# The first columns of x issued first and by token tile, and a thirteenth piece of the first quad outside the weight ring

## The chip, the cores and the metric

The kernel runs on one core of one Trainium2 chip. The time is the device time of that core, in microseconds (us); several executions are timed and their median is given. One further execution is taken by the profiler, and all rows below are from it; its times count from the start of its span.

## What is computed

One layer of a streaming encoder over 256 tokens of width 2048, all in float32:

```python
xn = rms_norm(x, norm_mix_g)
proj = xn @ w_in + b_in                       # 2048 -> 4608: q, k, v, u, v_sgu
y_a = sliding_window_sink_attention(q, k, v, attn_sinks)
y_b = chunked_spatial_gating(gelu(u), gelu(v_sgu), norm_v_g, w_spatial, b_spatial)
g_a, g_b = split(sigmoid(xn @ w_gate + b_gate))
h = x + (g_a * (y_a @ w_branch_a) + g_b * (y_b @ w_branch_b)) @ w_out
xn2 = rms_norm(h, norm_ffn_g)
# top-1 group of 4, top-2 of its 8 experts; 32 experts of 2048 -> 256 -> 2048
h = h + hierarchical_moe(xn2, routers, w_e_gate, w_e_up, w_e_down)
return rms_norm(h, norm_final_g)
```

The 32 experts hold 96 matrices of 2 MiB, 201 MB, and the kernel reads all of them.

## The kernel before

**Dense half.** The 256 tokens are two tiles of 128. A weight matrix comes in pieces of 512 rows by 512 columns (1 MiB) into four buffers `raw`. ScalarE rounds each to a high part `whi` (L594), VectorE makes the low part `wlo` (L963), and TensorE multiplies high by high, low by high and high by low (L1477 to L1479). The input itself is turned first: `x0` comes in four slices of 512 columns, x_in[0] to x_in[3], each issued between pieces of `w_in` on SyncE's queue (L427, L431, L408). The two gain vectors are issued ahead of them (L423). `turn_x(k4)` transposes slice k4 (L1495), VectorE multiplies by the gain (L992), ScalarE makes the high part (L620), VectorE the low part (L998). `first_piece` (L1534) is the first product; inside it stand `turn_x(1)` and `turn_x(2)`. ScalarE also sums the squares of x (L602), which needs all four slices.

**Expert half.** Tokens are gathered per expert by one-hot matrices, with room for 32 tokens per expert. Four experts are one quad, and there are eight quads, 0 to 7. Weights come in numbered pieces, 24 to a quad and 1 MiB each. In quad 0 the first 16 pieces are ordered by quarter of the 2048 rows and then by expert: piece 4*k4 + j has gate and up weights of expert j, quarter k4. In quad 1 pieces 4j to 4j+3 are expert j's: two for the first half of the rows and two for the second. The last eight pieces of a quad are the down weights. From piece 48 on, loads are "wide": one DMA of 2 MiB fills pieces n and n+1 (n even). This holds up to the last quad's expert 3.

Pieces live in a ring of 22 places of 8 KB per partition (`RING = 22`, `slot`, in pairs at `pair_kb`). Piece n goes to place n modulo 22. Places become free one after another as the dense half lets go of its buffers, so pieces 0 to 21 are loaded by an order written out by hand (the loop over 17, 12, 13, 10 and what follows). From piece 22 on SyncE runs a plain loop in order of n: it waits until the piece that held the place has been consumed, and issues the load. All loads go out on SyncE's one queue, so a wait for one piece holds all behind it. The releases are counted by TensorE: `gu_used` by the gate and up products (L1788 in quad 0, L1811 later), `d_used` by the first half of a down product and `d_full` by its four parts (L1845).

**Quad 0 on TensorE**, `first_quad_t`: for each quarter k4 a `gather` (L1889) and the four products `gate_up_first(j, k4)`. Quarters 0 and 1 gather from `tiles0`, copies of `resid` that ScalarE lays out contiguously and scaled (L813, `lay_out`), with the one-hot `hot`. Quarters 2 and 3 gather from `resid` itself with a stride of 16 elements, with the scaled one-hot `sel`. VectorE scales each result into `xe` in two halves (L1330); only the second half is signalled to TensorE.

Of the kernel before, what the change touches and what calls it, by code (L numbers as in the profile page):

```python
# [44 lines left out]
WIDE = 2  # L45
LOWEST = -3.0e38
# [20 lines left out]
def build_trunk(nc, a, out):  # L67
# [27 lines left out]
    with ExitStack() as ctx:  # L95
# [37 lines left out]
        tiles0 = [at(f"tiles0{q}", kb, [P, 4, TT, P]) for q, kb in enumerate((184, 194.5))]  # L133
# [123 lines left out]
        g_in, gv_in, spatial_in, sink_in = (sem(n) for n in ("g_in", "gv_in", "spatial_in", "sink_in"))  # L257
# [4 lines left out]
        resid_in, tables_in, br_in = (sem(n) for n in ("resid_in", "tables_in", "br_in"))  # L262
# [91 lines left out]

        def arrived(n):

            return sum((16 - 16 * (m % 2) if is_wide(m) else 16) if m >= 4 * QUAD else 32
                       for m in range(n % RING, n + 1, RING))
# [43 lines left out]
        def _(sp):  # L402
# [18 lines left out]

            for n, gain in enumerate(("norm_mix_g", "norm_ffn_g")):
                sp.dma_start(g_rows[n * KT:(n + 1) * KT, :],  # L423
                             a[gain].rearrange("a (k p) -> (a k) p", p=P)).then_inc(g_in, 16)
            for k in range(ROUND):
                cols = slice(k * COLS, (k + 1) * COLS)
                sp.dma_start(x0[:, :, cols], x_v[:, :, cols]).then_inc(x_in[k], 16)  # L427
                if k == 0:
                    sp.wait_ge(lo_made, 1)
                    for h, landed in enumerate((first_in, raw_in[0])):  # L430
                        sp.dma_start(raw[:, 0, h * KB:(h + 1) * KB].rearrange("p (k n) -> p k n", n=COLS),  # L431
                                     w_in_v[:, 2 * h:2 * h + 2, 0, :]).then_inc(landed, 16)
                else:
                    load_piece(0, k, w_in_v, 4 * k, 0)
# [3 lines left out]
            sp.dma_start(sink_row[:], wide(a["attn_sinks"])).then_inc(sink_in, 16)  # L438
# [3 lines left out]
            sp.dma_start(gv[:], wide(a["norm_v_g"])).then_inc(gv_in, 16)  # L442
# [19 lines left out]
            def load_slot(n):  # L462

                qd, m = divmod(n, PIECES)
                dst = slot[n % RING]
                if is_wide(n):
# [3 lines left out]
                    if is_down(n):  # L470
                        to = bass.AP(ring, ring_at(pair_kb[home]), [[ring_row, P], [D, 2], [1, D]])
                        sp.dma_start(to, wd_wide_v[QUAD * qd + (m - 4 * QUAD) // 2, :, :, :]).then_inc(slot_in[n % RING], 16)
                    else:
                        src = (wg_v, wu_v)[gate_up_homes(qd, m // 4).index(pair_kb[home])]
                        to = bass.AP(ring, ring_at(pair_kb[home]), [[ring_row, P], [FF, KT], [1, FF]])
                        sp.dma_start(to, src[QUAD * qd + m // 4, :, :, :]).then_inc(slot_in[n % RING], 16)
                elif is_down(n):
                    u, v = divmod(m - 4 * QUAD, QUAD if qd < LAST else 2)
                    if qd < LAST:
                        src = wd_v[QUAD * qd + v, :, u, :]  # L480
                        sp.dma_start(dst, src).then_inc(slot_in[n % RING], 16)
                    else:
                        src = wd_v[QUAD * qd:QUAD * qd + QUAD, :, v, u * COLS:(u + 1) * COLS].rearrange("e p n -> p e n")
                        sp.dma_start(dst.rearrange("p (e n) -> p e n", e=QUAD), src).then_inc(slot_in[n % RING], 16)
                elif qd:
                    j, h, u = m // 4, m // 2 % 2, m % 2
                    sp.dma_start(dst.rearrange("p (k f) -> p k f", f=FF),
                                 (wg_v, wu_v)[u][QUAD * qd + j, :, 8 * h:8 * h + 8, :]).then_inc(slot_in[n % RING], 16)
                else:
                    k4, j = divmod(m, 4)  # L490
                    for h, w in enumerate((wg_v, wu_v)):
                        sp.dma_start(dst[:, h * KB:(h + 1) * KB].rearrange("p (k f) -> p k f", f=FF),
                                     w[QUAD * qd + j, :, 4 * k4:4 * k4 + 4, :]).then_inc(slot_in[n % RING], 16)
# [8 lines left out]
            for n in range(1, NC):  # L502
                load_round(D_ROUND0 + n, full(w_out_v, n))
                if n == 1:
# [5 lines left out]
                    sp.dma_start(br[:, 0:NG], wide(a["b_router_group"])).then_inc(br_in, 16)  # L510
                    sp.dma_start(br[:, LG:NR], wide(a["b_router_expert"])).then_inc(br_in, 16)
# [76 lines left out]
        def _(act):  # L588
# [33 lines left out]

            xT_high(0)
# [5 lines left out]
            for k4 in range(1, ROUND):  # L629
                dense_hi(0, k4)  # L630
                xT_high(k4)
                if k4 < ROUND - 1:
                    for k in range(ROUND):
# [176 lines left out]
            def lay_out(q):  # L810

                for t in range(TT):
                    act.activation(tiles0[q][:, :, t, :],  # L813
                                   resid[:, t, :].rearrange("p (d k) -> p k d", k=KT)[:, 4 * q:4 * q + 4, :],
# [4 lines left out]
            lay_out(0)  # L819
            act.wait_ge(lg_full, TT + 1)  # L820
            lay_out(1)
# [135 lines left out]
        def _(dve):  # L957
# [79 lines left out]
            dve.wait_ge(sink_in, 16)  # L1037
# [91 lines left out]
            def rounds_v(n, r, first, last=False):  # L1129
# [9 lines left out]
                if first:  # L1139
                    inverse_mean(1, SGU_W)  # L1140
                    dve.wait_ge(gv_in, 16)
# [122 lines left out]
            dve.wait_ge(br_in, 32)  # L1264
# [210 lines left out]
        def _(pe):  # L1475
# [49 lines left out]
            def first_piece():  # L1525
# [3 lines left out]
                for h, ready in enumerate((first_hi, hi_made)):  # L1529
# [7 lines left out]
                    turn_x(h + 1)  # L1537
                pe.wait_ge(first_lo, 1)
                early_low(0)

# [239 lines left out]
            def gate_up_first(j, k4):  # L1780

                n = gate_up_at(0, j, k4)
                if j == 0:
                    pe.wait_ge(xe_by_dve, k4 + 1)
                pe.wait_ge(slot_in[n % RING], arrived(n))
                w = slot[n % RING].rearrange("p (u k f) -> p u k f", u=2, k=4)
                for c in range(4):
                    mm = pe.matmul(gu_bank(0, j)[c * CAP:(c + 1) * CAP, :], xe[:, 4 * k4 + c, j, :], w[:, :, c, :],  # L1788
# [3 lines left out]
            def gate_up(qd, j, h):  # L1792
# [4 lines left out]
                if j == 0:  # L1797
                    pe.wait_ge(xe_by_dve, 2 * qd + h + 3)
                    pe.wait_ge(xe_by_act, 8 * (qd - 1) + 4 * h + 4)
                n = gate_up_at(qd, j, 2 * h)  # L1800
                if is_wide(n):
                    if h == 0:
                        pe.wait_ge(slot_in[n % RING], arrived(n))
                        pe.wait_ge(slot_in[(n + 2) % RING], arrived(n + 2))
                else:
                    pe.wait_ge(slot_in[n % RING], arrived(n))
                    pe.wait_ge(slot_in[(n + 1) % RING], arrived(n + 1))
                w = pair[n % RING // 2][:].rearrange("p u (k f) -> p u k f", f=FF)
                for i in range(8):
                    c = i % 4  # L1810
                    mm = pe.matmul(gu_bank(qd, j)[c * CAP:(c + 1) * CAP, :], xe[:, 8 * h + i, j, :],  # L1811
                                   wide_columns(qd, j, 8 * h + i) if is_wide(n) else w[:, :, i, :],
# [22 lines left out]
            def down_block(qd, f, b):  # L1835

                for e in range(QUAD):
# [3 lines left out]
                    elif qd == LAST:  # L1841
                        w = slot[down_at(qd, f, b) % RING][:, e * COLS:(e + 1) * COLS]
                    else:
                        w = slot[down_at(qd, f, e) % RING][:, b * COLS:(b + 1) * COLS]
# [6 lines left out]
            def down(qd):  # L1851
                pe.wait_ge(hid_made, QUAD * qd + QUAD)
                for f in range(2):
                    for e in range(QUAD):
                        n = down_at(qd, f, e)
                        if not is_wide(n):
                            pe.wait_ge(slot_in[n % RING], arrived(n))
                        elif f == 0:
                            pe.wait_ge(slot_in[(n + e) % RING], arrived(n + e))
# [7 lines left out]
            def gather(qd, quarters=range(KT // 4)):  # L1867

                for q in quarters:
                    if qd == 0 and q < 2:  # L1870
                        pe.wait_ge(tiles0_made, TT * q + TT)
# [5 lines left out]
                    if q == 2 and qd:  # L1877
                        pe.wait_ge(xe_by_dve, 2 * qd + 3)
# [49 lines left out]
            def scatter(qd, units):  # L1928
                for u in units:
# [8 lines left out]
                    elif u == 0:  # L1938
                        pe.wait_ge(xe_by_dve, 2 * qd + 6)
# [54 lines left out]
            for b in range(NC):  # L1994
                for f in range(2):
                    n = down_at(LAST, f, b)
                    pe.wait_ge(slot_in[n % RING], arrived(n))
# [61 lines left out]
```

## Time and profile before

| | us |
|---|---|
| median of 3 runs | 1005.11 |
| lowest and highest of them | 1004.39, 1005.2 |
| profiled execution, its own time | 1004.42 |
| its span | 1002.7 |
| TensorE busy | 958.0 |
| VectorE busy | 394.4 |
| ScalarE busy | 330.3 |
| moved by DMA | 310.15 MB |

The span is what the profiler saw between the first and the last instruction; 1.7 us of the time lie around it. TensorE's busy time is modelled in its ends, so its large share alone does not say that it sets the pace. An engine that is busy is not always an engine that is waited for: the chain of work that ended last shows which one was.

### The profile page before, as it was taken

To read this page: it belongs to the slowest core of one execution; us is meant where nothing else is said; L and a number is where in the kernel's file an instruction comes from. 1 tells how busy PE (TensorE), PEld (TensorE's weight loads), DVE (VectorE), ACT (ScalarE), POOL (GpSimd) and SP (SyncE) were. 2 spreads that over 40 slices of the span, in tenths; PEclk is the share of its full clock that TensorE was granted. 3 is DMA by queue.
4 is the path that set the end of the run, shared out by engine and by line. 5 is a ranking of instruction groups with operands and counts; after the bars stand their busy time and mean duration, and the time that the engine had idled before them with its cause. 6 is when DMAs were issued, how large, how long until landed. Compare 5 with 4: busy or idle time off the path is not lost.

```text
span 1002.7 us, 12663 instructions
## 1 busy us (share of the span) xinstructions
PE 958.0 (96%) x5156; PEld 672.4 (67%) x5156; DVE 394.4 (39%) x542; ACT 330.3 (33%) x477; POOL 2.7 (0%) x14
## 2 busy tenths in 40 slices
PE   8999999999999999999999999999999897988995
PEld 7888888788888888888788556646464542726341
DVE  5746666665455455556443412120303021120204
ACT  5435554654334333343334311111111110201123
POOL 1000000000000000000000000000000000000000
PEclk9999999999999999999999999999999998989998
DMA  9755445558666566575779999999999999999995
GB/s 322 262 187 193 161 176 199 166 178 268 211 223 234 190 240 205 195 261 197 280 259 386 387 421 422 428 427 427 427 427 427 428 428 426 427 427 428 425 400 197
DMA packets 83729, 310.15 MB, mean 309 GB/s; under 512 B 10408, under 2 KB 11488, under 8 KB 70368
## 3 DMA queue, kind: packets, MB, share of 16 engines
q1 hardware_dynamic: 83680, 309.45, 80.3%
q8 instruction: 36, 0.59, 0.2%
q14 instruction: 13, 0.11, 0.0%
HBM read 307.33 MB, written 2.10 MB: 309 GB/s over the span
## 4 chain that ended last, share of the span: by engine, by line
PE 84%; DMA 12%; ACT 2%; DVE 1%; issue 1%; DVEq 0%; SPq 0%; ACTq 0%
PE bank L1477 16%; PE bank L1479 16%; PE bank L1478 16%; PE bank L1897 9%; PE bank L1811 7%; DMA ring<-in_w_e_up 6%; PE bank L1845 5%; DMA ring<-in_w_e_down 4%; PE bank L1942 4%; PE bank L1831 2%; PE bank L1788 1%; DMA pair<-in_w_e_down 1%; PE bank L1889 1%; PE bank L1547 1%; PE bank L1555 1%; PE bank L1964 1%
## 5 line engine op out<-in xcount | busy, mean ns | idle before, releaser
L963 DVE TENSOR_TENSOR wlo<-raw,whi 128x2048 fp32r<-128x2048 f32 x91 | 208.4, 2291 | 194.4 <-ACT whi L594 194.2
L594 ACT ACTIVATE whi<-raw 128x2048 fp32r<-128x2048 f32 x91 | 174.4, 1917 | 249.8 <-PE bank L1479 245.4
L1477 PE MATMUL bank<-whi,actT_hi 128*128 128x512 f32 x576 | 227.2, 394 | 0.5 <-DVE wlo L963 0.5
L1479 PE MATMUL bank<-wlo,actT_hi 128*128 128x512 f32 x576 | 224.5, 390 | 0.0
L1478 PE MATMUL bank<-whi,actT_lo 128*128 128x512 f32 x576 | 224.3, 389 | 0.0
L1477 PEld LDWEIGHTS bank<-whi,actT_hi 128*128 128x128 f32 x576 | 108.1, 188 | 25.4 <-issue 1.4
L1479 PEld LDWEIGHTS bank<-wlo,actT_hi 128*128 128x128 f32 x576 | 108.1, 188 | 22.8
L1478 PEld LDWEIGHTS bank<-whi,actT_lo 128*128 128x128 f32 x576 | 108.2, 188 | 21.6
L1811 PE MATMUL bank<-ring,xe 128*32 128x512 f32 x736 | 96.2, 664 | 13.5 <-DMA ring<-in_w_e_up 10.2
L1897 PEld LDWEIGHTS bank<-sel,resid 128*128 128x128 f32 x448 | 98.8, 311 | 6.1 <-issue 6.1
L1897 PE MATMUL bank<-sel,resid 128*128 128x128 f32 x448 | 101.1, 384 | 0.0
L1387 DVE TENSOR_TENSOR resid<-bank,resid 128x512 f32<-128x512 f32 x64 | 44.3, 692 | 117.4 <-PE bank L1942 117.4
L843 ACT ACTIVATE gu_rows<-bank 128x512 f32<-128x512 f32 x32 | 19.1, 597 | 174.2 <-PE bank L1811 151.2
L1811 PEld LDWEIGHTS bank<-ring,xe 128*32 128x32 f32 x736 | 23.7, 116 | 70.2 <-issue 68.1
L1942 PE MATMUL bank<-out_rows,selT 128*128 128x512 f32 x128 | 63.2, 615 | 1.5 <-issue 0.8
L1379 DVE TENSOR_TENSOR hid<-bank,s_act 128x64 f32<-128x64 f32 x32 | 7.1, 224 | 125.3 <-ACT s_act L849 125.3
L1942 PEld LDWEIGHTS bank<-out_rows,selT 128*128 128x128 f32 x128 | 20.5, 188 | 44.1 <-issue 44.1
L1831 PEld LDWEIGHTS bank<-fold,gu_rows 128*128 128x128 f32 x256 | 31.5, 192 | 26.2 <-ACT gu_rows L843 21.8
L834 ACT ACTIVATE xe<-bank,gP 128x128 f32<-128x128 f32 x56 | 16.0, 368 | 92.2 <-PE bank L1897 92.2
L1342 DVE TENSOR_TENSOR xe<-bank,gP 128x512 f32<-128x512 f32 x14 | 9.7, 692 | 88.2 <-PE bank L1897 88.2
L1831 PE MATMUL bank<-fold,gu_rows 128*128 128x32 f32 x256 | 32.8, 273 | 9.3 <-ACT gu_rows L843 9.3
L1845 PE MATMUL bank<-ring,hid 128*32 128x512 f32 x320 | 35.4, 593 | 1.0 <-DMA ring<-in_w_e_down 1.0
(239 smaller groups left out, 772.3 us busy)
## 6 DMA issues: line engine op xcount, KB each, us to landing
ring<-in_w_e_up SPq DMA_DIRECT2D x23, 2048.0 KB, 33.2
ring<-in_w_e_gate SPq DMA_DIRECT2D x23, 2048.0 KB, 38.9
ring<-in_w_e_down SPq DMA_DIRECT2D x20, 2048.0 KB, 35.2
raw<-in_w_gate SPq DMA_DIRECT2D x64, 512.0 KB, 4.7
raw<-in_w_in SPq DMA_DIRECT2D x56, 512.0 KB, 4.8
pair<-in_w_e_down SPq DMA_DIRECT2D x24, 1024.0 KB, 14.2
raw<-in_w_out SPq DMA_DIRECT2D x32, 512.0 KB, 4.8
pair<-in_w_e_gate SPq DMA_DIRECT2D x10, 1024.0 KB, 13.7
```

The lines of the kernel that those rows point to most:

```text
L594: return act.activation(whi[slot][:], src, ACT.Copy)
L843: act.activation(gu_rows[j % 2][:], gu_bank(qd, j)[:], ACT.Copy).then_inc(gu_out, 1)
L963: dve.tensor_tensor(wlo[s][:], raw[:, k, :], whi[s][:], ALU.subtract).then_inc(lo_made, 1)
L1387: dve.tensor_tensor(h, bank[dst][:], h, ALU.add).then_inc(added, 1)
L1477: pe.matmul(o, x_hi, w_hi, start=start, stop=False)
L1478: pe.matmul(o, x_lo, w_hi, start=False, stop=False)
L1479: return pe.matmul(o, x_hi, w_lo, start=False, stop=stop)
L1811: mm = pe.matmul(gu_bank(qd, j)[c * CAP:(c + 1) * CAP, :], xe[:, 8 * h + i, j, :], wide_columns(qd, j, 8 * h + i) if is_wide(n) else w[:, ...
L1831: mm = pe.matmul(gu_bank(qd, j)[:, f * CAP:(f + 1) * CAP], gu_rows[j % 2][:, f * P:(f + 1) * P], fold[:], start=True, stop=True)
L1845: mm = pe.matmul(bank[2 + b][e * CAP:(e + 1) * CAP, :], hid[:, e, f * CAP:(f + 1) * CAP], w, start=f == 0, stop=f == 1)
L1897: mm = pe.matmul(bank[6 + q % 2][:, h * P:(h + 1) * P], rows, sel[:, t, :, :].rearrange("p e s -> p (e s)"), start=t == 0, stop=t == TT - 1)
L1942: pe.matmul(bank[dst][:], selT[:, t * P:(t + 1) * P], out_rows[b][:], start=True, stop=True).then_inc(scat_full, 1)
```

## The change

It has two parts, and a few smaller ones that come with them.

1. **Start.** The first 512 columns of x are loaded in two DMAs, one for each token tile. That of tile 0 is the very first issue of SyncE, ahead of the gains; that of tile 1 takes the old place of the slice. TensorE waits for each by itself. `turn_x(2)` moves from inside `first_piece` to behind its low product. ScalarE runs a square root on a scratch element at the start, so that the table for it is loaded there.
2. **Ring.** Piece 12, the thirteenth of quad 0, goes to a buffer of its own, `spare`, of two parts in 184 to 188 and 194.5 to 198.5 KB. SyncE issues it after the loads of pieces up to 22, when the sums of squares and the last router product are done. Pieces 13 to 47 take the place one below their old one; from 48 on the place is the old one. The hand-written order keeps its places and has the numbers behind 12 raised by one. `held_before(n)` finds the last piece that held a place, and SyncE waits for it. In quad 1 the gate and up pieces of one product are no longer in one pair, so the product reads them at two offsets.
3. The space of `spare` was that of `tiles0`. Only quarter 0 is laid out now, at 84 KB; quarter 1 is gathered from `resid` with `sel`, as 2 and 3 are. ScalarE's second laying out is gone.
4. `xe_by_dve` is now signalled for both halves of each quarter in quad 0, and expert 0's product waits for the first half ahead of its first two column groups and for the second half ahead of the other two.
5. Semaphores for small rows are merged into `rows_in`.

```diff
+SPARE = 12
-        tiles0 = [at(f"tiles0{q}", kb, [P, 4, TT, P]) for q, kb in enumerate((184, 194.5))]
+        tiles0 = at("tiles0", 84, [P, 4, TT, P])
+        spare = at("spare", 184, [P, 4 * FF + 21 * P])
...
+        def place_of(n):
+            return (n - 1 if SPARE < n < WIDE * PIECES else n) % RING
+        def place_kb(n):
+            return pair_kb[place_of(n) // 2] + 8 * (place_of(n) % 2)
+        def held_before(n):
+            return max((m for m in range(n) if m != SPARE and place_of(m) == place_of(n)), default=-1)
...
+            sp.dma_start(x0[:, 0, 0:COLS], x_v[:, 0, 0:COLS]).then_inc(x_first, 16)
             for n, gain in enumerate(("norm_mix_g", "norm_ffn_g")):
...
-                sp.dma_start(x0[:, :, cols], x_v[:, :, cols]).then_inc(x_in[k], 16)
+                ts = slice(1 if k == 0 else 0, TT)
+                sp.dma_start(x0[:, ts, cols], x_v[:, ts, cols]).then_inc(x_in[k], 16)
...
-            for k, n in enumerate((17, 12, 13, 10)):
+            for k, n in enumerate((18, 13, 14, 10)):
                 if k == 3:
                     await_used(sp, DENSE - 3)
-                    load_slot(18)
                     load_slot(19)
+                    load_slot(20)
...
-            load_slot(14)
             load_slot(15)
+            load_slot(16)
             await_used(sp, DENSE - 1)
-            for n in (16, 20, 21):
+            for n in (17, 21, 22):
                 load_slot(n)
+            sp.wait_ge(ssq_made, 3 * TT)
+            sp.wait_ge(lg_full, TT + 1)
+            load_slot(SPARE)
-            for n in range(RING, PIECES * NQ):
+            for n in range(RING + 1, PIECES * NQ):
                 if is_wide(n) and n % 2:
                     continue
-                gone = n + 1 - RING if is_wide(n) else n - RING
+                gone = max(held_before(n), held_before(n + 1)) if is_wide(n) else held_before(n)
...
+            act.wait_ge(ident_made, 1)
+            act.activation(table_junk[:], ident[:, 0:1], ACT.Sqrt)
             xT_high(0)
...
-            lay_out(0)
-            act.wait_ge(lg_full, TT + 1)
-            lay_out(1)
+            lay_out()
...
-                    half_quarter(q, 0)
+                    half_quarter(q, 0).then_inc(xe_by_dve, 1)
...
-                pe.wait_ge(x_in[k4], 16)
+                pe.wait_ge(x_in[k4] if k4 else x_first, 16)
                 for t in range(TT):
+                    if k4 == 0 and t == 1:
+                        pe.wait_ge(x_in[0], 16)
...
-                    turn_x(h + 1)
+                    if h == 0:
+                        turn_x(1)
                 pe.wait_ge(first_lo, 1)
                 early_low(0)
+                turn_x(2)
...
                 if j == 0:
-                    pe.wait_ge(xe_by_dve, k4 + 1)
+                    pe.wait_ge(xe_by_dve, 2 * k4 + 1)
...
                 for c in range(4):
+                    if j == 0 and c == 2:
+                        pe.wait_ge(xe_by_dve, 2 * k4 + 2)
...
-                        rows_of = tiles0[q] if q < 2 else resid.rearrange("p t (d k) -> p k t d", k=KT)[:, 4 * q:4 * q + 4, :, :]
-                        to = hot if q < 2 else sel
+                        rows_of = tiles0 if q == 0 else resid.rearrange("p t (d k) -> p k t d", k=KT)[:, 4 * q:4 * q + 4, :, :]
+                        to = hot if q == 0 else sel
```

## Rows read from the trace of the kernel before

**Rows 1.** The page's 40 slices of the span: DMA share in tenths, then GB/s
```profile
DMA  9755445558666566575779999999999999999995
GB/s 322 262 187 193 161 176 199 166 178 268 211 223 234 190 240 205 195 261 197 280 259 386 387 421 422 428 427 427 427 427 427 428 428 426 427 427 428 425 400 197
```

**Rows 2.** The chain that ended last, in order of time: start us, us, what
```profile
762.69 25.93 DMA ring<-in_w_e_up
...
970.90 14.39 DMA pair<-in_w_e_down
```

**Rows 3.** Stretches: length, busy time by engine, granted clock, DMA share, GB/s
```profile
561.00:564.50 3.50, 3.44 (x32) 0.94 (x32) 1.19 (x9) 0.23 (x2) 0.00 (x0) 1.00 0.50 159
562.50:563.00 0.50, 0.50 (x12) 0.13 (x4) 0.00 (x0) 0.00 (x0) 0.00 (x0) 1.00 0.00 0
```

**Rows 4.** Timeline of SyncE's queue, loads of pieces 22, 38, 46, 48, 50, 62
```profile
562.18 0.33 SPq L481 DMA_DIRECT2D pair<-in_w_e_down  x1
...
596.80 0.33 SPq L487 DMA_DIRECT2D pair<-in_w_e_gate  x1
...
620.65 0.33 SPq L481 DMA_DIRECT2D pair<-in_w_e_down  x1
...
622.37 0.33 SPq L476 DMA_DIRECT2D ring<-in_w_e_up  x1
...
629.17 0.33 SPq L476 DMA_DIRECT2D ring<-in_w_e_gate  x1
...
660.25 0.33 SPq L476 DMA_DIRECT2D ring<-in_w_e_gate  x1
```

**Rows 5.** Stretches of the expert half
```profile
564.00:600.00 36.00, 33.87 (x254) 18.40 (x246) 5.85 (x21) 4.53 (x11) 0.00 (x0) 0.95 1.01 421
627.00:628.00 1.00, 1.00 (x11) 0.31 (x13) 0.66 (x3) 0.61 (x2) 0.00 (x0) 1.00 0.96 401
628.00:629.00 1.00, 1.00 (x16) 0.33 (x12) 0.32 (x1) 0.00 (x0) 0.00 (x0) 1.00 1.13 475
628.00:664.00 36.00, 34.56 (x245) 21.67 (x238) 2.38 (x6) 6.75 (x18) 0.00 (x0) 1.00 1.01 428
```

**Rows 6.** The chain: fillers, gathers of quarters 1 and 2; then a stretch
```profile
553.68 3.28 PE bank L1484 x14
...
564.70 2.00 PE bank L1889 x16
...
570.84 3.70 PE bank L1889 x16
...
592.00:596.00 4.00, 4.00 (x28) 1.13 (x24) 0.15 (x1) 0.00 (x0) 0.00 (x0) 0.63 1.01 422
```

**Rows 7.** The start: two steps of the chain, then the timeline
```profile
0.81 0.40 SPq L423
...
1.72 4.50 DMA x<-in_x
...
4.92 0.24 PE L1572 MATMUL bank<-ident,g_rows 32*128 32x32 f32 x1
...
6.27 1.09 PE L1495 MATMUL bank<-ident,x 128*128 128x128 f32 x8 [1.11 <-DMA x<-in_x]
...
7.77 1.23 ACT L620 ACTIVATE actT_hi<-xs 128x512 fp32r<-128x512 f32 x2 [5.68 <-DVE xs L992]
...
8.90 1.04 ACT L626 ACTIVATE whi<-raw 128x1024 fp32r<-128x1024 f32 x1
...
10.08 1.17 PE L1534 MATMUL bank<-whi,actT_hi 128*128 128x512 f32 x4 [1.38 <-ACT whi L626]
...
18.66 1.92 ACT L602 ACTIVATE sq<-x 128x2048 f32<-128x2048 f32 x1 [2.48 <-DMA x<-in_x]
...
22.37 1.14 ACT L620 ACTIVATE actT_hi<-xs 128x512 fp32r<-128x512 f32 x2
...
23.80 2.00 PE L1547 MATMUL bank<-whi,actT_hi 128*128 128x512 f32 x8
```

More of the change, by code:

```diff
@@ L353, in is_wide, with spare_part @@
             return WIDE * PIECES <= n < PIECES * LAST + 4 * (QUAD - 1)
+        def place_of(n):
[4 more added lines that the diff above has]
+            return max((m for m in range(n) if m != SPARE and place_of(m) == place_of(n)), default=-1)
         def arrived(n):
             return sum((16 - 16 * (m % 2) if is_wide(m) else 16) if m >= 4 * QUAD else 32
-                       for m in range(n % RING, n + 1, RING))
+                       for m in range(n + 1) if m != SPARE and place_of(m) == place_of(n))
+        def spare_part(u, c, n):
+            return bass.AP(spare, 21 * P * u + c * FF, [[4 * FF + 21 * P, P], [1, n * FF]])
         def ring_at(kb):
@@ L464, in load_slot @@
                 qd, m = divmod(n, PIECES)
-                dst = slot[n % RING]
+                dst = slot[place_of(n)]
                 if is_wide(n):
@@ L632, in _ @@
                 if k4 < ROUND - 1:
+                    act.wait_ge(x_first, 16)
                     for k in range(ROUND):
@@ L1783, in gate_up_first @@
                 if j == 0:
-                    pe.wait_ge(xe_by_dve, k4 + 1)
-                pe.wait_ge(slot_in[n % RING], arrived(n))
-                w = slot[n % RING].rearrange("p (u k f) -> p u k f", u=2, k=4)
+                    pe.wait_ge(xe_by_dve, 2 * k4 + 1)
+                if n == SPARE:
+                    pe.wait_ge(spare_in, 32)
+                else:
+                    pe.wait_ge(slot_in[place_of(n)], arrived(n))
+                w = slot[place_of(n)].rearrange("p (u k f) -> p u k f", u=2, k=4)
                 for c in range(4):
-                    mm = pe.matmul(gu_bank(0, j)[c * CAP:(c + 1) * CAP, :], xe[:, 4 * k4 + c, j, :], w[:, :, c, :],
+                    if j == 0 and c == 2:
+                        pe.wait_ge(xe_by_dve, 2 * k4 + 2)
+                    mm = pe.matmul(gu_bank(0, j)[c * CAP:(c + 1) * CAP, :], xe[:, 4 * k4 + c, j, :],
+                                   bass.AP(spare, c * FF, [[4 * FF + 21 * P, P], [21 * P, 2], [1, FF]]) if n == SPARE else w[:, :, c, :],
                                    start=k4 == 0, stop=k4 == 3)
@@ L1802, in gate_up @@
                     if h == 0:
-                        pe.wait_ge(slot_in[n % RING], arrived(n))
-                        pe.wait_ge(slot_in[(n + 2) % RING], arrived(n + 2))
-                else:
-                    pe.wait_ge(slot_in[n % RING], arrived(n))
-                    pe.wait_ge(slot_in[(n + 1) % RING], arrived(n + 1))
-                w = pair[n % RING // 2][:].rearrange("p u (k f) -> p u k f", f=FF)
+                        pe.wait_ge(slot_in[place_of(n)], arrived(n))
+                        pe.wait_ge(slot_in[place_of(n + 2)], arrived(n + 2))
+                else:
+                    pe.wait_ge(slot_in[place_of(n)], arrived(n))
+                    pe.wait_ge(slot_in[place_of(n + 1)], arrived(n + 1))
+                low, high = sorted(ring_at(place_kb(n + u)) for u in range(2))
                 for i in range(8):
@@ L1811, in gate_up @@
                     mm = pe.matmul(gu_bank(qd, j)[c * CAP:(c + 1) * CAP, :], xe[:, 8 * h + i, j, :],
-                                   wide_columns(qd, j, 8 * h + i) if is_wide(n) else w[:, :, i, :],
+                                   wide_columns(qd, j, 8 * h + i) if is_wide(n) else bass.AP(ring, low + i * FF, [[ring_row, P], [high - low, 2], [1, FF]]),
                                    start=h == 0 and i < 4, stop=h == 1 and i >= 4)
@@ L1869, in gather @@
                 for q in quarters:
-                    if qd == 0 and q < 2:
-                        pe.wait_ge(tiles0_made, TT * q + TT)
+                    if qd == 0 and q == 0:
+                        pe.wait_ge(tiles0_made, TT)
                     else:
```

60 lines of the change are left out of this document (31 added, 29 removed).

## The prediction, made before the change was run

> **What bounds the kernel now.** I read the slices first [rows 1]: bytes per second vary over the first half, and from about slice 22 on they stand near 427 GB/s to the end, with the DMA share at 9. Then the chain of work that ended last, in order of time [rows 2]: the expert half holds long pieces of pure DMA, four of them from 762.69 to 985, of which the first and the last stand there. So TensorE waits for weights, and the end of the kernel is the end of one stream of expert weights plus a tail that this change does not touch. For such a kernel an edit counts only if it moves the start of the stream, its bytes, or an idle stretch in it. The bytes stay. I therefore looked in the stretches for idle time of the DMA [rows 3, 5]: there is one stretch, 561.0 to 564.5, at 159 GB/s; after it stand 421 and 428, and 427 in the slices that follow [rows 1]. Last I read when SyncE issues the pieces around the change [rows 4] and TensorE's steps that release their slots [rows 6], then the first 24 us [rows 7], which set when everything later begins, because in the dense half TensorE is busy throughout.
>
> **The idle stretch, and what the extra piece gives.** 3.5 us at 159 instead of 421 GB/s lack (421 - 159) x 3.5 = 917 KB, or 2.2 us [rows 3, 5]. Piece 22 is issued at 562.18, when the first expert matmul has freed slot 0 [rows 4]; the stream behind it has the effect of one at full rate from 563.8 (by 564.5 it has moved 0.3 MB, as if it had run 0.7 us at 421). So a restart costs 1.6 us from the issue, and the old stream ended, by the same reckoning, at 563.8 - 2.2 = 561.6. Piece 12 outside the ring waits only for the sum of squares and the last router product. Both are done when TensorE begins its filler products at 553.68 [rows 6], well before 561.6. It is one MiB, 1.049 MB / 421 = 2.5 us, so it covers the hole: it ends at 564.1, and piece 23 takes over without a break. The stream is then 2.2 us ahead. This is the gain that the change has in the ring, and it lasts only if no new hole comes.
>
> **What the shift by one costs.** Piece n behind the spare takes place n - 1, up to n = 47. From n = 48 on (the wide loads of 2 MiB) the place is again n modulo 22. So 47 lies in place 2 and 48/49 in places 4/5: place 3 stays empty for a round, and from 48 on the lead of one piece has turned round. I worked out who held each place before. Pieces 38 to 47 wait for the same predecessors as now. 48/49 wait for piece 28 where they waited for 27: 27 is consumed by the second half of quad 1's expert 0, 28 by the first half of expert 1. 50 to 58 slip by one half step each in the same way. 60/61 wait for piece 40, a down piece, where they waited for 39; their issue moves to that of piece 62, 660.25 [rows 4]. In rows: 48 is issued at 622.37 now and at the time of 629.17 after.
>
> Does the stream still have work until then? From 563.8 pieces 22 to 47 (26 MiB, 27.26 MB) take 27.26 / 421 = 64.7 us, so 48 begins at 628.5. The trace agrees: issued at 622.37, the wide pieces change the rate (401 to 475 GB/s) only at 628 [rows 5]. The queue is thus served in order, and today 48 has about 6 us to spare less 1.6 of restart. After the change this stream is ahead, so it runs dry sooner.
>
> TensorE, which releases the places, also moves. Quarter 1 of the first gather no longer has its own tidy tile but reads `resid` with a stride. Its 16 matmuls take 2.00 us now, the same 16 on `resid` 3.70 [rows 6]: +1.7 us for all later releases of quads 0 and 1. The other new wait lets expert 0's first two column groups start after half of `xe`; bounds 0 to 0.43 us per quarter (the duration of `xe`). I take 0, because groups 2 and 3 still wait for the second half and the next gather needs the whole array. Two further terms have bounds: TensorE stood at half clock for part of 592 to 596 (granted mean 0.63) [rows 6], about 1.7 us of the down product. It may fall elsewhere or not at all: -1.7 to +1.7, I take 0.
>
> The sum after the change, in times of the old trace:
> - the spare ends at 564.1; 23 to 45 (23 MiB) take 57.3, to 621.4. Piece 46 is issued at 620.65 + 1.7 and flows from 623.95: 2.6 us idle. (38, the first of the down group, comes at 596.80 + 1.7 + 1.6 = 600.1, before 37 is through at 601.5: no hole, by 1.4.)
> - 46 and 47 are through at 628.9. 48 is issued at 629.17 + 1.7 and flows from 632.5: 3.6 us idle. Today 628.5, so 4.0 late.
> - 48 to 59, 12.58 MB at 428, take 29.4, to 661.9. 60 is issued at 660.25 + 1.7 and flows from 663.55: 1.6 idle. Today 628.5 + 29.4 = 657.9, so 5.6 late.
>
> From piece 64 on all predecessors have the old distance or older, the stream is late and the releases only by 1.7 us, so the backlog is larger than today and no further hole comes. TensorE has its waits only later [rows 2], so 5.6 us reach the end. Bounds: with the clock term gone 3.9, doubled 7.3; a restart of 0.9 us (nothing moves until 563.0) gives 4.9.
>
> The Trainium skill (DMA: Bandwidth & Descriptors, Specifications) gives about 0.6 us to the first byte on SyncE's path; a restart at that price would make it 4.6 us, by my sum 1.0 less. The row decides here: nothing from 562.5 to 563.0 [rows 3], over 0.8 after the issue, and then a ramp.
>
> **The start.** Now TensorE turns the gains at 4.92 and waits with x until 6.27; ScalarE makes the high parts from 7.77 and the first weights from 8.90; the first product runs at 10.08 [rows 7]. From there TensorE has work without a break. x's first columns are issued at 1.72 behind the gains, whose first issue stands at 0.81, and land at 6.22 (1.72 + 4.50). With the first token tile issued at 0.81 instead and half the size, and the second tile in the fourth issue, turning can begin right behind the gains (5.2), 1.1 us earlier, and the same 1.1 us carry through to the first product, if the first weights have landed by 7.8; their issue slips by one slot (0.4 us, the length of an issue) but the stream in front of them starts earlier. It is not all kept: the third quarter's high part ends with 23.5 (22.37 + 1.14) and TensorE uses it at 23.80, 0.3 us later. That ScalarE chain begins at 18.66, with the landing of x's last columns, the tenth half-MiB of a stream that runs without pause. What this gains is only what the stream starts earlier: 0 to 0.9 us, I take 0.45. So TensorE ends up 0.3 + 0.4 = 0.7 us early, with bounds 0.1 and 1.1. Moving the third turning behind the first low product adds nothing to the sum of TensorE's work. Loading the square-root table early takes a load from ScalarE behind the start, and nobody in the chain waits for that; it only helps to keep the gain: 0. ScalarE's second laying out goes too, at a place where the chain runs over VectorE and TensorE: 0. Everything behind the start, the stream's start included, moves by this 0.7.
>
> Together: 1004.4 (the profiled execution) + 5.6 - 0.7 = 1009.3. That execution is 0.7 us under the median of the three runs shown; on the median it would be 1010.0. I take 1009.6.
>
> **Rivals.**
> 1. Faster, the way the edit reads: the extra piece fills the hole and nothing is lost later. 1004.4 - 2.2 - 0.7 = 1001.5. The place is piece 48: this holds if the stream still has bytes queued when expert 1 of quad 1 has run its first half, that is from the point where the backlog at 626 is over 6 us larger than I count. For: the first hole is real, and at 622 SyncE is still 6 us ahead of the transfer. Against: the jump of the rate at 628, which fixes the backlog within 1 us. Chance 0.07.
> 2. The ring costs less: the half-clock stretch goes, or the restart is as short as the first byte. 1004.4 + 3.9 - 0.7 = 1007.6, both together 1006.9. Chance 0.16.
> 3. The ring costs more: the half clock falls twice, or piece 38 too comes late (its margin is 1.4 us), 1004.4 + 7.3 - 0.2 = 1011.5. Chance 0.10.
> 4. The start gives nothing and the shift nothing either, because the spare's mebibyte is merely moved: 1004.4 to 1005.1. For: the bytes and the queue are the same. Against: the empty place. Chance 0.05.
> The forecast itself (1008.3 to 1010.8) has 0.62.
>
> **How the numbers follow.** A measurement of this kernel tells about 0.2%, 2 us, from no change. Slower by more: the forecast, rival 3 and nearly all of 2, 0.87. Within: rival 4 and a little of 2 and 1, 0.07. Faster: 0.06. The range for 8 in 10 takes the forecast and most of rivals 2 and 3: 1006.2 to 1011.8.
>
> **What would show it.** Right: in the new trace the DMA share stays at 1 through 562 to 564; the chain of issues has the first wide load (48) about 7 us later than now against quad 1; the rate falls in up to three stretches near 621 to 632 and 660, some 8 us together; the first product of TensorE at 9.0; the gathering of quarter 1 at 3.7 us; the last pure DMA piece of the chain ends 5 us later. Wrong: no idle DMA between 615 and 665 (rival 1), or a hole near 600 (rival 3), or x landing no earlier than now (start worth 0.1).

## The result and the profile after

The changed kernel takes 1009.30 us (median of 7 runs, 1007.25 to 1010.34) against 1004.39 (median of 7, beside them). The ratio on record is 1.0039, with an interval of 1.0029 to 1.0049: 3.9 us slower, with bounds of 2.9 and 4.9. It is not the quotient of the two medians (1.0049); where the two differ, this text goes by the recorded ratio and its interval. The profiled execution took 1008.73 (span 1007.0), 4.3 more than that of before (1004.42). Three executions of the runs below took 1.5 to 5 times as long as the others of their kernel; they are left out of the ratios.

The slices of the page, again share in tenths and GB/s. Against [rows 1], slice 23 has risen from 387 to 416, and slices 25 to 27 have fallen from 422, 428 and 427 to 366, 388 and 398:

```profile
DMA  9755445558666666675879998999999999999995
GB/s 327 259 194 198 155 166 196 178 178 266 225 222 208 216 220 210 206 263 174 314 261 387 416 420 366 388 398 428 428 428 427 428 426 429 426 428 427 427 398 208
```

Stretches of the changed kernel (columns as in [rows 3]):

```profile
560.00:564.00 4.00, 4.00 (x33) 1.44 (x29) 1.56 (x9) 0.00 (x0) 0.00 (x0) 1.00 0.99 398
620.00:624.00 4.00, 4.00 (x34) 1.27 (x27) 0.82 (x2) 0.60 (x1) 0.00 (x0) 1.00 0.57 195
624.00:628.00 4.00, 3.98 (x16) 1.92 (x15) 2.77 (x4) 0.00 (x0) 0.00 (x0) 1.00 1.01 420
628.00:630.00 2.00, 2.00 (x23) 0.64 (x25) 0.98 (x3) 0.61 (x2) 0.00 (x0) 1.00 0.14 57
630.00:632.00 2.00, 1.85 (x20) 0.34 (x12) 0.00 (x0) 0.08 (x1) 0.00 (x0) 1.00 0.63 123
632.00:634.00 2.00, 1.43 (x12) 1.12 (x16) 0.06 (x1) 0.74 (x2) 0.00 (x0) 1.00 0.83 336
660.00:664.00 4.00, 4.00 (x40) 1.17 (x36) 0.00 (x0) 1.34 (x3) 0.00 (x0) 1.00 0.77 242
664.00:700.00 36.00, 34.54 (x219) 17.38 (x211) 7.98 (x15) 5.17 (x13) 0.00 (x0) 1.00 1.01 428
```

The hole of [rows 3] is closed (398 GB/s; 159 before). Three others stand behind it. By the bytes that they lack against the full rates of 421 and 428 GB/s they are worth (421 - 195) x 4 / 421 = 2.1 us, 3.2 + 0.4 = 3.6 us (the mean of 57 and 123 for 4 us, then 336 for 2 us) and (428 - 242) x 4 / 428 = 1.7 us. That is 7.5 us in place of the 2.2 of before. SyncE's queue shows what each ends with (as [rows 4]: the spare's two halves first, then the loads of pieces 46, 48 and 60):

```profile
553.14 0.33 SPq L514 DMA_DIRECT2D spare<-in_w_e_gate  x1
553.51 0.43 SPq L514 DMA_DIRECT2D spare<-in_w_e_up  x1
...
621.67 0.80 SPq L501 DMA_DIRECT2D pair<-in_w_e_down  x2
630.19 0.33 SPq L496 DMA_DIRECT2D ring<-in_w_e_up  x1
...
661.27 0.33 SPq L496 DMA_DIRECT2D ring<-in_w_e_up  x1
```

Piece 48 is issued at 630.19 where it was 622.37, and piece 60 at 661.27, the time of piece 62 before plus 1.0. The chain of work that ended last shows the strided gather in quad 0, and its last piece of pure DMA (start us, us, what):

```profile
559.91 4.14 PE bank L1823 x32
564.06 3.69 PE bank L1925 x16
567.75 4.14 PE bank L1823 x32
...
975.45 14.51 DMA pair<-in_w_e_down
```

Quarter 1's gather takes 3.69 instead of 2.00 us [rows 6]. The last expert weights land at 989.96 instead of 985.29 [rows 2], 4.7 us later. The start, against [rows 7]:

```profile
1.58 3.78 PE L1510 MATMUL bank<-ident 128*128 128x128 f32 x16 [1.58 <-POOL ident L593]
5.29 0.31 PE L1602 MATMUL bank<-ident,g_rows 32*128 32x32 f32 x1
5.53 1.10 PE L1523 MATMUL bank<-ident,x 128*128 128x128 f32 x8
...
7.03 1.23 ACT L645 ACTIVATE actT_hi<-xs 128x512 fp32r<-128x512 f32 x2 [4.73 <-DVE xs L1018]
...
9.35 1.17 PE L1562 MATMUL bank<-whi,actT_hi 128*128 128x512 f32 x4 [1.38 <-ACT whi L653]
...
18.27 1.92 ACT L627 ACTIVATE sq<-x 128x2048 f32<-128x2048 f32 x1 [2.50 <-DMA x<-in_x]
...
35.36 0.50 PE L1503 MATMUL bank<-whi,actT_hi 128*128 128x512 f32 x1
```

The first product runs 0.73 us earlier (9.35 for 10.08). ScalarE's sum of squares, which waits for x's last columns, begins 0.39 earlier (18.27 for 18.66). TensorE's second chunk begins at 35.36; in the trace of before it began at 35.88.

### The profile page after: what moved, and what is told of

Same layout as the page of the kernel before. It is cut to its first block, busy times and chain, and to the rows that moved or that the text cites. A ratio compares the mean times of both kernels' runs of the same rounds, so it can differ in the third digit from the quotient of the medians.

```text
span 1007.0 us, 12664 instructions
## 1 busy us (share of the span) xinstructions
PE 961.5 (95%) x5156; PEld 677.4 (67%) x5156; DVE 394.4 (39%) x542; ACT 327.1 (32%) x475; POOL 2.7 (0%) x14
## 4 chain that ended last, share of the span: by engine, by line
PE 82%; DMA 13%; ACT 2%; issue 1%; DVE 1%; DVEq 0%; POOL 0%; ACTq 0%; POOLq 0%
PE bank L1503 16%; PE bank L1505 15%; PE bank L1504 15%; DMA ring<-in_w_e_down 9%; PE bank L1847 7%; PE bank L1933 7%; PE bank L1881 5%; PE bank L1978 4%; DMA ring<-in_w_e_up 3%; PE bank L1867 2%; PE bank L1823 2%; DMA pair<-in_w_e_down 1%; PE bank L1925 1%; PE bank L1577 1%; PE bank L1585 1%
## 5 line engine op out<-in xcount | busy, mean ns | idle before, releaser
L1847 PE MATMUL bank<-ring,xe 128*32 128x512 f32 x896 | 115.2, 655 | 16.5 <-DMA ring<-in_w_e_up 10.8
L1847 PEld LDWEIGHTS bank<-ring,xe 128*32 128x32 f32 x896 | 28.9, 115 | 83.4 <-issue 82.8
```

## The experiments

Twelve kernels ran. Each was timed beside the kernel before, whose median stands behind "against". The theory throughout is that of the prediction: three holes, each ended by a release of TensorE. Where "last weights" stands, it is the end of the chain's last pure DMA piece in the one profile of that kernel (985.29 before, 989.96 after).

### The two parts alone

`start_only` is the kernel before with part 1 of the change; `ring_only` is the changed kernel with the old start.

> The start of the change alone (x's first columns first and by token tile, the early square-root table, the third turning behind the first low product), on the kernel before. Theory (the start is worth what x's last columns land earlier plus 0.3 us): TensorE's second chunk begins at about 35.4 instead of 35.88, and the end moves by the same, so 0.5 us faster, ratio 0.9995, with the hole of the DMA at 561 to 564 still there and no other. Rival (the start is hidden or its value is lost behind the DMA-bound half): ratio 1.000. Rival (the start is worth the full 0.7 to 1.1 us of the first product): ratio 0.9990.

Measured: 1004.40 against 1005.54, ratio 0.9990 (0.9981 to 0.9998). The second chunk begins at 35.64, 0.24 earlier. The last weights land at 985.45, not earlier than before: in this profile the gain does not reach them.

> The ring of the change alone, with the start of the kernel before. Theory (three new holes in the stream at pieces 46, 48 and 60): 5 us slower, ratio 1.005, with the DMA at half its rate near 621 to 624, nearly idle 629 to 633 and slow again 661 to 664. Rival (the slowdown comes from the two parts together, as the start moves releases against the stream): ratio under 1.002.

Measured: 1009.01 against 1005.54, ratio 1.0047 (1.0034 to 1.0060); last weights 989.26. The holes are at the same pieces, the first of them smaller (0.8 us). TensorE kept its full clock in quad 0 here, and piece 46 is issued at 621.28, 0.4 earlier than in the change:

```profile
620.00:624.00 4.00, 4.00 (x31) 1.30 (x24) 0.43 (x2) 0.60 (x1) 0.00 (x0) 1.00 0.91 332
628.00:632.00 4.00, 3.46 (x32) 0.78 (x24) 0.91 (x3) 0.78 (x2) 0.00 (x0) 1.00 0.39 96
660.00:664.00 4.00, 4.00 (x40) 1.04 (x32) 0.00 (x0) 1.74 (x3) 0.00 (x0) 1.00 0.74 229
```

So the loss is the ring's. The start by itself is a small gain in this run; two later runs with the same loads of x (`start_fill` and `start_two_fillers`) do not tell it from none.

### One line in the kernel before

```diff
                 gone = n + 1 - RING if is_wide(n) else n - RING
+                if WIDE * PIECES <= n < WIDE * PIECES + RING - 2:
+                    gone += 1
```

> The kernel before, with one line more: the wide loads 48 to 66 wait for the piece behind the one they waited for, as in the change. No spare piece, no shift, no strided gather. Theory: 48 flows at 629.17 + 1.6 = 630.8 instead of 628.5, 60 at 660.25 + 1.6 = 661.85 instead of 657.9: 3.9 us slower, ratio 1.0039. Rival (the order of waits is harmless because the queue is deep): ratio 1.000.

Measured: 1008.95 against 1005.54, ratio 1.0033 (1.0020 to 1.0046); last weights 989.97, the same as in the whole change. Its stretches:

```profile
620.00:624.00 4.00, 4.00 (x33) 1.13 (x34) 1.02 (x2) 0.39 (x1) 0.00 (x0) 1.00 1.02 410
628.00:632.00 4.00, 4.00 (x37) 1.19 (x36) 1.14 (x4) 0.61 (x2) 0.00 (x0) 1.00 0.44 121
660.00:664.00 4.00, 4.00 (x44) 1.25 (x40) 0.00 (x0) 1.19 (x2) 0.00 (x0) 1.00 0.79 254
```

There is no spare piece, no shift and no strided gather, and yet the holes at pieces 48 and 60 are there, and nearly the whole loss. Only the hole at piece 46 is missing, for the stream is not ahead here. In its place the old hole at 562 stands (178 GB/s from 560 to 564): the three are worth 2.3, 3.3 and 1.6 us, 7.2 together where the change has 7.5. TensorE's half clock in quad 0 is not what did it: it lasted as long in the profile of `start_only`, where the rate from 628 to 632 is 461 GB/s and falls no lower than 389 from 660 to 664. This is the run that names the cause: the wait for one piece more, at a place where the queue is about to run dry.

### The empty place one quad later

```diff
-WIDE = 2
+WIDE = 3
```

> The whole change, but wide loads and the old places begin with piece 72 instead of 48 (WIDE = 3), so the empty place comes a quad later, when the stream is behind TensorE's releases. Theory (the empty place costs because it meets a dry queue): the holes at 48 and 60 go, the one near 621 stays; pieces 62 on start 1.0 us later than before, 0.3 to 0.8 for narrow loads in quad 2, less 0.5 for the start: 1005.2 on a before of 1004.4, ratio 1.0005 to 1.0015, 4 us faster than the change. Rival (the spare piece, the split pairs or the strided gather cost the 4 us): ratio stays at 1.004 or rises, as quad 2 is then read from split pairs too.

Measured: 1006.36 against 1005.54, ratio 0.9998 (0.9988 to 1.0007); last weights 987.70. The holes at 48 and 60 are gone, the one at 46 is there:

```profile
620.00:624.00 4.00, 3.98 (x31) 1.24 (x34) 1.79 (x4) 0.00 (x0) 0.00 (x0) 1.00 0.33 137
624.00:628.00 4.00, 3.98 (x19) 1.27 (x8) 1.42 (x3) 0.60 (x1) 0.00 (x0) 1.00 0.92 338
628.00:632.00 4.00, 4.00 (x36) 1.91 (x38) 2.33 (x5) 0.61 (x2) 0.00 (x0) 1.00 1.02 424
660.00:664.00 4.00, 4.00 (x44) 1.29 (x40) 0.00 (x0) 0.69 (x3) 0.00 (x0) 1.00 1.03 426
```

The change's loss is undone. One thing beside the empty place differs too: quad 2 comes in single loads, each of which waits for its own place alone (48 for piece 26), and they run at 421 GB/s from 634 to 660 where the wide loads of before have 427. But the kernel is no faster than before: the 2.2 us of hole at 562 have become 2.7 + 0.8 = 3.5 us at 621 to 628. The ring is full there. The stream, being ahead, has nothing it may load until quad 1's first product frees a place.

This profile must be read with care. The eleven times fall into two groups, five from 1003.24 to 1005.34 and six from 1006.36 to 1006.66, and the profiled execution (1006.51) is of the slower one. The median lies there too, so it stands higher than the recorded ratio says. TensorE was at half clock for 6.8 us in quad 0, and piece 46 was issued at 623.24, 1.6 later than in the change.

### The strided gather

`strided_q1` is the kernel before with the gather of quarter 1 as in the change:

```diff
...
-                        rows_of = tiles0[q] if q < 2 else resid.rearrange(...)
-                        to = hot if q < 2 else sel
+                        rows_of = tiles0[0] if q == 0 else resid.rearrange(...)
+                        to = hot if q == 0 else sel
```

The second laying out and the wait for it go too.

> The kernel before, with quarter 1 of the first gather read from resid with its stride, as in the change, and ScalarE's second laying out gone. No spare piece, no other waits. Theory: its 16 matmuls take 3.70 us instead of 2.00 and all releases up to quad 1 come 1.7 us later; the stream of before has small margins there (1.35 us at piece 46, about 1 us at piece 62), so it costs 0.4 to 1 us, ratio 1.0004 to 1.0010. Rival (TensorE's releases set the pace here, the full 1.7 us reach the end): ratio 1.0017. Rival (hidden): 1.000.

Measured: 1005.54 against 1005.27, ratio 1.0006 (0.9997 to 1.0016); last weights 985.86, 0.6 later. The size is as expected, but the interval holds 1. The reverse, in the changed kernel:

```diff
...
-                        rows_of = tiles0 if q == 0 else resid.rearrange(...)
-                        to = hot if q == 0 else sel
+                        rows_of = tiles0 if q < 2 else resid.rearrange(...)
+                        to = hot if q < 2 else sel
```

> The whole change, but quarter 1 is gathered from the tidy copy of quarter 0, so the gather has its old speed (the values of this quarter are those of another: part of the computation is left out, the work is the same). Theory (each hole ends with a release by TensorE, so the 1.7 us of the gather count in full): the start of piece 60 moves from 5.6 to 3.9 us late, 1.7 us faster than the change, ratio to before 1.0022 to 1.0030. Rival (the gather is covered): as the change, ratio 1.004.

Measured: 1008.66 against 1005.27, ratio 1.0035 (1.0022 to 1.0047). This missed the expected range. Against the change (1.0039) it is a gain of the right sign that its interval does not separate from none. The profile offers a reason, for the one execution that it shows: the gather is back at 1.98 us, but piece 48 is issued at 630.09, as late as in the change. TensorE's mean clock from 588 to 600 was 0.72 here and 0.86 in the change, and by an estimate from these two (12 us x 0.14) that takes 1.7 us back:

```profile
588.00:600.00 12.00, 11.43 (x79) 4.94 (x81) 1.78 (x8) 2.58 (x7) 0.00 (x0) 0.72 1.01 420
```

Both ideas together:

> Both of the last two ideas in the change: wide loads from piece 72 on, and quarter 1 gathered from the tidy copy of quarter 0 (its values are another quarter's; part of the computation is left out). Theory: only the hole at 46 is left and is 1.7 us shorter; the stream is ahead of that of before by at most 1.35 us there, less 0.3 to 0.8 for narrow loads in quad 2, and 0.5 of the start come on top: ratio 0.9985 to 0.9995, the most that this spare piece can give. Rival (the spare gives its full 2.2 us): ratio 0.9975.

Measured: 1003.97 against 1005.27, ratio 0.9991 (0.9982 to 1.0000); last weights 985.73. One hole is left, shorter:

```profile
620.00:624.00 4.00, 4.00 (x31) 1.33 (x24) 0.40 (x2) 0.60 (x1) 0.00 (x0) 1.00 0.63 219
624.00:628.00 4.00, 3.98 (x20) 1.93 (x22) 2.87 (x6) 0.40 (x2) 0.00 (x0) 1.00 0.93 344
628.00:632.00 4.00, 3.36 (x32) 0.78 (x24) 0.81 (x3) 0.78 (x2) 0.00 (x0) 1.00 1.01 414
```

The hole is worth 1.9 + 0.7 = 2.6 us, where `jump72` had 3.5. The kernel is no better than the new start alone (0.9990). Even so placed, the spare piece gives nothing that these runs can tell from none; the full 2.2 us (0.9975) lie just outside the interval.

### TensorE's clock in quad 0

The half-clock stretch of [rows 6] comes and goes between executions: within 588 to 600 the mean clock is 0.86 in the profiles of before, of after and of `strided_q1`, 0.72 in `start_only`, `late48`, `jump72`, `tidy_q1`, `jump72_tidy_q1` and `start_two_fillers`, 1.00 in `ring_only` and `x_only`. By an estimate from these shares of 12 us it delays the releases by 0 to 3.4 us. Fillers, small products whose result nobody uses, should take it out of the comparison:

```diff
                     if j == 1:
                         turn_weights(0)
                         count_left()
+                    keep_clock(3 if j == QUAD - 1 else 2, ident[:], bank[5][:, 0:P])
```

> The whole change with nine small filler products (128 columns, 0.25 us each) between the folding steps of quad 0, where TensorE fell to half clock for 3.4 or 6.8 us in most profiles and not at all in some. Theory (each new hole ends with a release by TensorE, so its pace from the first quad to quad 1 reaches the end): if the fillers keep the clock, they cost 1 to 2 us and give 1.7 to 3.4 back, so the profile shows no half clock from 585 to 600, and the ratio is 1.001 to 1.003 below that of the change or, where gain and cost cancel, the same as it, 1.004. Rival (the holes have another cause): the ratio does not follow the time of piece 48's issue.

Measured: 1008.27 against 1004.61, ratio 1.0036 (1.0023 to 1.0049). The clock stays up in the profile (1.00 for 588 to 600), but the folding steps are 1.5 us longer, and piece 46 is issued at 621.78, where the change has 621.67. Gain and cost cancel, and the ratio stays. That fits the theory but does not test it, since the release has not moved. What changed is the scatter: five times from 1007.95 to 1008.40, where the change has seven from 1007.25 to 1010.34. That would follow if the clock in quad 0 made the scatter, but these are few times, and in `jump72_fill` below it did not shrink.

> The kernel before with the new start and the same fillers. Here the stream has no new hole, so TensorE's pace in quads 0 and 1 should not matter: ratio as start_only, 0.999, whether the half clock is there or not. Rival (TensorE's pace matters in every version): it moves with the issue of piece 46, by up to 2 us.

Measured: 1003.96 against 1004.61, ratio 0.9996 (0.9987 to 1.0005). Piece 46 is issued at 620.73, 0.9 earlier than in `start_only`, and the end does not follow: last weights 986.10 against 985.45. But x's last columns were seen late in this profile, at 19.10, and the second chunk began at 36.22, 0.6 later than in `start_only`.

> The change with wide loads from piece 72 on, and the fillers. One hole is left (at piece 46) and its end is TensorE's first release in quad 1. Theory: if the fillers keep the clock and the release comes 1 us earlier, the end does too: ratio 0.9985 to 0.9995; if the release does not move, 0.9998 as without them.

Measured: 1005.20 against 1004.61, ratio 1.0009 (0.9999 to 1.0018). The release of 46 came 1.5 us earlier than in `jump72` (621.76 for 623.24) and the last weights 2.4 us earlier (985.30), as the theory has it; the timed ratio does not show it. The two profiled executions explain the disagreement in part: that of `jump72` (1006.51) is from its slower group, that of `jump72_fill` (1004.10) is the fastest of its twelve. With single profiles the times count: what this pair says is open.

### What the start is worth, and what sets it

`x_only` has the new loads of x, without the early table and with the third turning in its old place.

> Of the start only the loads of x (first token tile first, the rest behind the gains), without the early square-root table and with the third turning in its old place. Theory (the gain is the earlier landing of x's last columns): TensorE's second chunk still begins near 35.4 instead of 35.88. Rival (the table load behind the start would hold ScalarE and give the gain back): 35.9.

Measured: one time, 1004.24. The second chunk begins at 35.73, between the two. The sum of squares starts at 18.50, 0.16 before that of before, and the chunk gains 0.15. So the chunk follows the landing of x's last columns here, and no more than that; neither expected value is met.

The last run cuts the fillers ahead of the gains:

```diff
-            keep_clock(8, ident[:], bank[1][:, 0:P])
+            keep_clock(2, ident[:], bank[1][:, 0:P])
```

> The new start alone, with two instead of eight filler products ahead of the gains. In the changed kernel the eight fillers end at 5.36 and are what the turning of x waits for, no longer x. Theory (what the start is worth is set by the landing of x's last columns, seen at ScalarE's sum of squares near 18.3 to 18.5): the first products may run up to 1 us earlier, but TensorE's second chunk still begins between 35.2 and 35.7, ratio as start_only, 0.999. Rival (the fillers now set the start): second chunk up to 1 us earlier, near 34.6, ratio 0.998. A third way: without the fillers the clock rises later and the first products are slower, so the chunk comes at 36 or later.

Measured: 1004.74 against 1004.68, ratio 1.0000 (0.9991 to 1.0009). The turning starts earlier and now waits for x's second tile, and the first product is hardly earlier:

```profile
4.03 1.11 PE L1502 MATMUL bank<-ident,x 128*128 128x128 f32 x4
...
5.48 1.11 PE L1502 MATMUL bank<-ident,x 128*128 128x128 f32 x4 [0.34 <-DMA x<-in_x]
...
9.08 1.34 PE L1541 MATMUL bank<-whi,actT_hi 128*128 128x512 f32 x4
...
18.41 1.92 ACT L604 ACTIVATE sq<-x 128x2048 f32<-128x2048 f32 x1 [2.49 <-DMA x<-in_x]
...
35.53 0.50 PE L1482 MATMUL bank<-whi,actT_hi 128*128 128x512 f32 x1
```

The second chunk stays at 35.53, so the fillers do not set it. The timed ratio (1.0000) lies above the interval of `start_only` (0.9981 to 0.9998); the two intervals overlap.

All fourteen profiles together say what does set it. From the start of the sum of squares to the second chunk it is 17.09 to 17.13 us in eight of the nine with the early table and the moved turning (17.29 in `after_fill`), and 17.22 to 17.28 in the four others that kept the old order, `x_only` among them. The fourteenth is `ring_only` (18.01, chunk at 36.59), which had TensorE at half clock until 11.1. The first product, meanwhile, began anywhere from 8.88 to 9.93 in the nine. So the chunk follows the landing of x's last columns, and the table and the turning together are worth 0.1 us.

That landing is no fixed thing either. Over the eight profiles with the new start and its eight fillers it is seen at 18.16 to 19.10, and the chunk begins at 35.26 to 36.22 (mean 35.59); with the old start, at 18.56 to 18.68, and the chunk at 35.84 to 35.91 in three of four. The mean gain is 0.3 us, and one profile with the new start (`start_fill`) is later than all three of the old.

No version here beats both kernels by more than the new start alone does.

## Why the prediction was right

**Which holes, and when.** The sum put 2.6, 3.6 and 1.6 us of idle DMA at pieces 46, 48 and 60; the trace has 2.1, 3.6 and 1.7. All three were issued 0.7 us ahead of the sum's 622.35, 630.87 and 661.95 (at 621.67, 630.19 and 661.27), which is what the sum takes off for the start in a term of its own. The step that carried it was to ask of every later piece who held its place before, and whether the stream still has work when that holder goes. `late48` shows this wait alone to cost 3.3 per mille, where the whole change costs 3.9. `jump72` shows the loss gone when the same wait is put where the backlog is deep, if with single loads in quad 2. One reading of the numbering was wrong: from piece 64 on the predecessors were to have the old distance or older. By the code, 64/65 wait for 44 where they waited for 43, and 66/67 for 46 instead of 45; from 68 on it is as before. Nothing hung on it, for the stream ran at 428 GB/s from 664 to 700.

**That the loss reaches the end.** The holes cost 7.5 - 2.2 = 5.3 us more than before, everything behind the start begins about 0.5 earlier, and the last weights land 4.7 us later. The prediction had 5.6 - 0.7 = 4.9. That the two agree to 0.2 us is in part luck: `ring_only`, without the new start, has its last weights 0.7 us earlier than the change, and by its recorded ratio the change costs 3.9 us, so 4.9 stands at the upper end of the interval.

**The restart.** It was taken as 1.6 us from the issue, from one place [rows 3, 4]. Piece 48 confirms it: issued at 630.19, 2 us at 123 GB/s to 632 and 2 us at 336 to 634 make 0.92 MB, which 428 GB/s move in 2.1 us, so the stream stands as if begun at 631.9, 1.7 after the issue. The first bytes moved between 631.1 and 631.2, 0.9 after the start of the issue and 0.6 after its end (an issue takes 0.33). The Trainium skill gives about 0.6 us for the first byte (DMA: Bandwidth & Descriptors, Specifications). The trace agrees if one counts from the end of the issue; but a restart at that price, counted as the sum counts it, would have begun 1.1 us too early, for it is the time to the first byte and not to the full rate.

**The gather.** The term of 1.7 us was right in TensorE's time (3.69 for 2.00). What it costs at the end is less sure: alone 0.6 us, taken out of the change 0.4 per mille, neither told from nothing by its interval. The changed wait inside the first products is worth 0, as taken: they start 0.5 earlier and last 4.14 instead of 3.64 us, so gather and products of quarter 2 take 7.83 us together where they took 7.84.

**The clock.** The bounds of -1.7 to +1.7 us on this term were what other executions show.

**The start.** Its size was too high and its first step was wrong. It was taken as 0.7. The profile of after has 0.52 at the second chunk and 0.66 at the issue of piece 22 (561.52 for 562.18), but that was one of the early ones: over the eight profiles with this start the gain is 0.3 in the mean at either place, with piece 22 issued at 561.47 to 562.51. So the agreement at 0.7 is luck. Of the 0.7, 0.3 were to come from ScalarE's order, where the fourteen profiles leave 0.1, and the rest from the earlier landing. The 0.4 us between 0.7 and 0.3 lie well inside the range. The turning was to begin at 5.2, behind the gains; it began at 5.53, because TensorE's fillers ran at half clock for longer (3.78 instead of 3.41 us) and pushed the gains from 4.92 to 5.29. So the first product came 0.73 earlier, not 1.1. The second step, that x's last columns limit the gain, made this harmless, and the constant 17.1 us behind their landing bears it out.

**The rivals.** The first (1001.5) rested on a backlog 6 us deeper than counted. The rate falls to 57 GB/s just where the count has the queue empty. The second had the half clock or most of the restart go; the profile has both, 0.86 for the clock from 588 to 600 and 1.7 us for the restart. The third had a hole near 600 as its sign; the change runs at 422 GB/s from 588 to 600 and again from 600 to 604. The fourth, that the ring costs nothing, is excluded by `ring_only` (1.0034 to 1.0060).

## What to carry to other kernels

A buffer that brings one transfer forward pays only up to the next place where the ring is full: look for that place first. Here it was 60 us on, at quad 1's first release, and left nothing of the 2.2 us. When the numbering of a ring changes, list for each later load the holder it waits for before and after, and hold the time of that release, plus a restart, against the time at which the stream runs dry; where a load waits one holder longer with the queue near empty, the wait counts in full (`late48`), while a quad later it cost nothing that shows (`jump72`).

## What the runs showed of the hardware

TensorE's clock is not the same from execution to execution of like work. At the start it rises from 1.2 to 2.4 GHz between 4.4 us (`jump72`) and 11.1 us (`ring_only`), though the engine worked on fillers from 1.58 on. The traces' clock records begin with this rise, and the views show 1.00 for the time ahead of it; the half clock stands in the lengths: the eight products that turn x's first columns took 1.97 us in `ring_only` and 1.09 before. In the folding steps of quad 0, where it works on small products, the clock falls to half for 0, 3.4 or 6.8 us.

Such differences move a profile's releases by up to 3 us: of the kernels with the old ring, `x_only` issues piece 48 at 620.43 and `start_only` at 623.31. That is more than several of the effects looked for here. The DMA-bound end hides it: their last weights land at 985.25 and 985.45.

A queue that has run empty costs 1.6 to 1.7 us from the issue of the next load until the stream stands as if at its full rate, at both places where this was read (pieces 22 and 48). The first bytes come 0.9 us behind the start of the issue.
